# First mixer: the gated short convolution's products and sums move from VectorE to GpSimd, its chunks come in the order c, v, b, and the layer norm's schedule is renumbered

## The chip, the core and the metric

The kernel is one program on one core of a Trainium2 chip. The time is the device time of one execution in microseconds (us); the number that counts is the median of the runs. Engines are named as in the profile: PE is TensorE (PEld its weight loads), DVE is VectorE, ACT is ScalarE, POOL is GpSimd, SP is SyncE.

## What is computed

Two transformer-like blocks on 256 tokens of width 2048, all in float32. The change touches the first half of the first block only, the three mixers between the input product and the output product:

```python
u = rms_norm(x, norm_mix_pre) @ w_in                       # 2048 -> 3*768 (a) + 2*768 (b) + 512 (c)
b_gate, c_gate, v = split(u_a)
y_a = b_gate * causal_depthwise_conv(c_gate * v, conv_a_w) # 3 taps
y_b = silu(layer_norm(causal_depthwise_conv(val * sigmoid(gate), conv_b_w) + conv_b_bias))  # 31 taps
y_c = multiscale_pool(u_c)                                 # windows 2, 4, 8, 16, then a small product
y = concat([y_a, y_b, y_c]) @ w_out
```

Behind it come the norm, the gated MLP, and the second block (mLSTM, block attention, a merge, an MLP).

## The kernel before

Channels lie on partitions and the 256 tokens on the free axis. Every large product is made to float32 accuracy from three cheaper ones. A weight tile `raw` is split into a high part (ScalarE's copy, `split` at L1113, recorded as L1128) and a low part (VectorE's subtraction, `split` at L1757, recorded as L1752), and an activation likewise; TensorE then runs high by high, high by low and low by high (L692 to L694).

The work is counted in **pieces**. A piece is 1024 columns of split weights and 24 matmuls of 128x256. The first product is 68 pieces, numbers 0 to 67, four to a chunk of 256 output channels (`CHUNKS1`, L564 to L567, 17 chunks); pieces 68 to 99 are the output product (`MIXED` gives their order). Four slots hold split weights, so ScalarE may split piece n when TensorE is through with piece n-4 (`freed_by`, L479), VectorE follows ScalarE, and TensorE waits for VectorE's low part (L700).

Each engine runs its own instruction list in order, and everything else is hung on the piece numbers: after the split of piece n an engine does what `first_mixer(n)` gives it (L898 on TensorE, L1274 on ScalarE, L2006 on VectorE). `ends_1` (L501) calls `chunk_end_1(c, o)` when n is o pieces behind the last piece of chunk c. At o = 4 VectorE takes the chunk's sum out of PSUM (`take_whole`, L1784). For the short convolution a chunk "v" then brings, on VectorE, the product `cv` = c_gate * v at o = 4, four multiply-adds and the product with b_gate at o = 6 and the low part at o = 8; ScalarE makes the first tap at o = 5 and the high part at o = 7, where it waits for `a_mixed`. There are three such branches j = 0, 1, 2, of two 128-channel tiles each. With 4c+3 as last piece of chunk c, the chunks that end a branch have their last pieces 43, 55 and 67.

The 31 taps of the long convolution are 93 steps of two instructions (`tap_b`, L1906), spread evenly by VectorE over the pieces from `TAPS_FROM` on:

```python
TAPS_FROM, TAPS_OVER = 14, 59
TAP_END = [TAPS_FROM + (31 * j + 30) * TAPS_OVER // 93 for j in range(3)]   # 33, 52, 72
```

The layer norm needs all taps: `MEAN_SUM` is the piece ahead of which TensorE sums the channels (72, L909), VectorE centers and ScalarE squares behind their splits of piece 75, VectorE folds the squares, and TensorE sums them ahead of piece `VAR_SUM` (74, L803). Root, scale, affine and SiLU follow at numbers 77 to 81. A wait of TensorE at either sum stops the whole product.

GpSimd makes the trailing means for the pool mixer (`pool_tile`, L1661) when chunks 6 and 7 are out, and later sums of squares for the norms (L1700). It does nothing between.

Of the kernel before, what the change touches and what calls it, by code (L numbers as in the profile page):

```python
# [93 lines left out]
def build(nc, xT, params, consts, positions, w_in, w_out, w_up, w_down,  # L94
# [8 lines left out]
    ALU, ACT, AX = mybir.AluOpType, mybir.ActivationFunctionType, mybir.AxisListType  # L103
# [13 lines left out]
    with ctx:  # L117
# [134 lines left out]
        def sem(name):  # L252
# [159 lines left out]
        WARM = 7  # L412
        SUMMED_PAIRS = {0: 7, 1: 1, 2: 2, 3: 3, 4: 6}

        TAPS_FROM, TAPS_OVER = 14, 59
        TAP_END = [TAPS_FROM + (31 * j + 30) * TAPS_OVER // 93 for j in range(3)]
        MEAN_SUM, CENTER, SQUARE, VAR_SUM, VAR_FOLD, VAR_ROOT, VAR_SCALE, AFFINE, SILU = (
            TAP_END[2] + d for d in (0, 3, 3, 2, 3, 5, 5, 6, 7))

        ROUND = 1.5 * 2.0 ** 23  # L420
        PI_BELOW = 3.1415925
# [142 lines left out]

        CHUNKS1 = [(kind, j) for j in range(3) for kind in ("val", "gate")]
        CHUNKS1 += [("pool", j) for j in range(2)]
        CHUNKS1 += [(kind, j) for j in range(3) for kind in ("b", "c", "v")]  # L567
        COLUMN1 = {"b": 0, "c": 768, "v": 1536, "val": 2304, "gate": 3072, "pool": 3840}
        COLUMN2 = {"q": 0, "k": 1024, "v": 2048, "o": 3072, "aq": 4104, "ak": 5128, "av": 6152,
                   "gm": 7176, "ga": 9224}  # L570
# [541 lines left out]
        def _(act):  # L1112
# [100 lines left out]
            def chunk_end_1(c, o):  # L1213

                kind, j = CHUNKS1[c]
                if o == 5 and kind == "gate":
                    act.wait_ge(first_combined, c + 1)
                    nc.scalar.activation(tanh_b[:, :, :], tanh_b[:, :, :], ACT.Tanh, scale=0.5).then_inc(tanh_ready, 1)
                elif o == 5 and kind == "v":
                    act.wait_ge(cv_ready, j + 1)  # L1220
                    for t in range(2):
                        nc.scalar.activation(conv_a[:, t, :], cv[:, t, 2:2 + T], ACT.Copy,
                                             scale=P("conv_a_w", 12 + 2 * j + t)).then_inc(conv_a_started, 1)
                elif o == 7 and kind == "v":
                    act.wait_ge(a_mixed, j + 1)
                    nc.scalar.activation(act_split[:, 2 * j:2 * j + 2, 0:T], conv_a[:, :, :],
                                         ACT.Copy).then_inc(a_hi, 1)
# [425 lines left out]
        @block.gpsimd  # L1653
        def _(pool):
            nc.gpsimd.memset(glu[:, :, 0:30], 0.0).then_inc(cleared, 1)
            nc.gpsimd.memset(cv[:, :, 0:2], 0.0).then_inc(cleared, 1)
            nc.gpsimd.memset(pool_in[:, :, 0:16], 0.0).then_inc(cleared, 1)
            pool.wait_ge(cleared, 3)
            pool.wait_ge(small_loaded, 32)

            def pool_tile(g, done):  # L1661

                t, source = g % 2, pool_in[:, g % 2, :]
                for s in range(g + 1):
                    w, out = 1 << s, pool_sum[:, s % 2, :]
                    at_least(pool, pool_step, done)
                    nc.gpsimd.tensor_tensor(out[:, 2 * w - 1:16 + T], source[:, 2 * w - 1:16 + T],
                                            source[:, w - 1:16 + T - w], ALU.add).then_inc(pool_step, 1)
                    done, source = done + 1, out
                pool.wait_ge(pool_step, done)  # L1670
                w = 2 << g
                if t == 0:
                    at_least(pool, pool_summed, g // 2)

                nc.gpsimd.tensor_tensor(pooled[:, t, 0:16], source[:, 16:32], K("pool_first", 16 * g, 16), ALU.mult
                                        ).then_inc(pool_step, 1)
                nc.gpsimd.tensor_scalar(pooled[:, t, 16:T], source[:, 32:16 + T], 1 / w, None, ALU.mult
                                        ).then_inc(pool_step, 1)
                pool.wait_ge(pool_step, done + 2)
                nc.gpsimd.tensor_tensor(pooled[:, t, :], pooled[:, t, :], pool_in[:, t, 16:16 + T], ALU.subtract  # L1680
                                        ).then_inc(pool_step, 1)
                if t:
                    pool.wait_ge(pool_step, done + 3)
                    pool.sem_inc(pooled_ready, 1)
                return done + 3

            pool_done = 0
            for j in range(2):
                pool.wait_ge(first_combined, CHUNKS1.index(("pool", j)) + 1)
                for t in range(2):  # L1690
                    pool_done = pool_tile(2 * j + t, pool_done)

            def sum_squares(norm):

                at_least(pool, stat_summed, SUMMED_BEFORE[norm])
                for q in range(1, 8 if norm in PRE else 6):
                    pool.wait_ge(squares_ready, 8 * SUMMED[norm] + q + 1)
                    if q > 1:
                        pool.wait_ge(squares_added, ADDED_BEFORE[norm] + q - 1)
                    nc.gpsimd.tensor_tensor(square_sum[:, :, :],  # L1700
                                            square_sum[:, :, :] if q > 1 else squares[:, 0, :, :],
                                            squares[:, q % 2, :, :], ALU.add).then_inc(squares_added, 1)
                pool.wait_ge(squares_added, ADDED_BEFORE[norm] + (7 if norm in PRE else 5))
                nc.gpsimd.tensor_tensor(square_sum[:, 0, :], square_sum[:, 0, :], square_sum[:, 1, :], ALU.add
                                        ).then_inc(squares_added, 1)

            for norm in SUMMED:
                if norm == N_POST2:
                    pool.wait_ge(x_settled, 16)
                if norm in POST:  # L1710
                    sum_squares(norm)
                if norm == N_POST1:
                    pool.wait_ge(piece_used, USED_CREDIT + M1 + 2)
                    nc.gpsimd.memset(up_in[:, :, 0:2], 0.0).then_inc(cleared, 1)
                elif norm == N_PRE2:
                    pool.wait_ge(x_ready, 16 * (POST[N_POSTF1] + 1))
                    nc.gpsimd.memset(qk_in[:, :, 0:3], 0.0).then_inc(cleared, 1)
                    nc.gpsimd.memset(v_tok[:, :, T:T + 1], 1.0).then_inc(cleared, 1)
                    pool.wait_ge(piece_used, USED_CREDIT + W2 + 2)
                    nc.gpsimd.memset(k_in[:, :, 0:3], 0.0).then_inc(cleared, 1)  # L1720
# [3 lines left out]
        def _(dve):  # L1724
# [199 lines left out]
            def chunk_end_1(c, o):  # L1924
                kind, j = CHUNKS1[c]
                if o == 4:
                    out = {"val": val_b, "gate": tanh_b, "b": b_gate, "c": c_gate, "v": conv_a}.get(kind)
                    if kind == "pool":
                        at_least(dve, pooled_ready, j)
                        out = pool_in[:, :, 16:16 + T]  # L1930
                    else:
                        out = out[:, :, :]
                    take_whole(c, out)
                if kind == "gate" and o == 6:
                    dve.wait_ge(tanh_ready, j + 1)

                    stt(glu[:, 2 * j:2 * j + 2, 30:30 + T], tanh_b[:, :, :], 1.0, val_b[:, :, :], ALU.add, ALU.mult
                        ).then_inc(glu_ready, 1)
                elif kind == "v" and o == 4:
                    dve.wait_ge(first_combined, c + 1)  # L1940
                    tt(cv[:, :, 2:2 + T], c_gate[:, :, :], conv_a[:, :, :], ALU.mult).then_inc(cv_ready, 1)
                elif kind == "v" and o == 6:
                    for k in (1, 0):
                        for t in range(2):
                            dve.wait_ge(conv_a_started, 2 * j + t + 1)
                            if k == 0:
                                dve.wait_ge(vector_step, steps.all(but=1))
                            stt(conv_a[:, t, :], cv[:, t, k:k + T], P("conv_a_w", 6 * k + 2 * j + t),
                                conv_a[:, t, :], ALU.mult, ALU.add).then_inc(vector_step, steps.one())
                    dve.wait_ge(vector_step, steps.all())  # L1950
                    tt(conv_a[:, :, :], conv_a[:, :, :], b_gate[:, :, :], ALU.mult).then_inc(a_mixed, 1)
                elif kind == "v" and o == 8:
                    dve.wait_ge(a_hi, j + 1)
                    tt(act_split[:, 2 * j:2 * j + 2, T:2 * T], conv_a[:, :, :],
                       act_split[:, 2 * j:2 * j + 2, 0:T].bitcast(f32), ALU.subtract).then_inc(a_split, 1)
# [626 lines left out]
```

## Time and profile before

| | |
|---|---|
| median of 3 runs | 2436.34 us (2435.49 to 2437.22) |
| profiled execution | 2437.26 us |
| its span | 2435.5 us |
| busy, PE / DVE / ACT / POOL | 2414.1 / 1635.5 / 1190.6 / 59.3 us |
| TensorE clock granted, mean over the span | 0.998 of full |

The span is what the profiler saw between the first and the last instruction; the profiled execution took 1.76 us more than it. "Idle before" in a row is the time for which that engine stood still ahead of the instruction, and behind the arrow stands what ended it. A matmul's record overlaps the next one's, so the distance of starts, not the length of a record, is its cost. For VectorE's records too the next one starts up to 0.1 us ahead of the end shown.

### The profile page before, as it was taken

The page shows a single profiled execution, that of the slowest core. Times are in us where ns is not written, and L with a number is a line of the kernel's source. Part 1 is how long each engine was busy: PE and PEld are TensorE (multiplying, and loading weights), DVE is VectorE, ACT ScalarE, POOL GpSimd, SP SyncE. Part 2 cuts the span into 40 slices and gives each one's busy share as a digit, 9 for nine tenths or more (in the row PEclk, how much of TensorE's full clock was granted, in tenths as well). Part 3 has the DMA queues.
Part 4 walks back from the last instruction along what each step waited for, and adds up shares of the span by engine and source line. Part 5 has one row for each costly group of instructions (what it writes and reads, how often), then busy time and mean ns, then how long its engine had stood idle before and what let it go on. Part 6 is the DMA issues. An engine that isn't in the chain of part 4 may idle for free.

```text
span 2435.5 us, 48725 instructions
## 1 busy us (share of the span) xinstructions
PE 2414.1 (99%) x20658; PEld 2388.6 (98%) x20658; DVE 1635.5 (67%) x2097; ACT 1190.6 (49%) x1453; POOL 59.3 (2%) x57
## 2 busy tenths in 40 slices
PE   9999999999999999999999999999999999999999
PEld 9999999999999999999999999999999999999998
DVE  8998587765776577687777655554866555555554
ACT  6445655534554455665654444445543443444444
POOL 0300100000000000100000000001000000000001
PEclk9999999999999999999999999999999999999999
DMA  9565556555565555565555566655465655655552
GB/s 295 174 190 174 191 177 202 192 190 190 190 199 194 195 190 189 166 199 172 184 165 185 167 193 196 194 190 191 160 207 196 197 192 190 194 195 196 194 191 104
DMA packets 308076, 459.51 MB, mean 189 GB/s; under 512 B 14789, under 2 KB 156370, under 8 KB 307922
## 3 DMA queue, kind: packets, MB, share of 16 engines
q1 hardware_dynamic: 304112, 456.34, 57.8%
q8 instruction: 118, 1.93, 0.3%
q10 hardware_dynamic: 3810, 0.94, 0.2%
q14 instruction: 36, 0.29, 0.0%
HBM read 455.15 MB, written 2.11 MB: 188 GB/s over the span
## 4 chain that ended last, share of the span: by engine, by line
PE 82%; DVE 3%; ACT 1%; issue 1%; DMA 0%; DVEq 0%; ACTq 0%
PE ps L692 25%; PE ps L694 25%; PE ps L693 25%; PE ps L788 1%; DVE w_split L1752 1%; PE ps L786 1%; PE ps L789 1%; ACT w_split L1128 1%; PE ps L785 0%; DVE square_sum L1752 0%; PE ps L732 0%; PE ps L728 0%; PE ps L729 0%; DVE val_conv L1755 0%; DVE y L1752 0%
## 5 line engine op out<-in xcount | busy, mean ns | idle before, releaser
L1752 DVE TENSOR_TENSOR w_split<-raw,w_split 128x1024 fp32r<-128x1024 f32 (+1 forms) x856 | 1046.6, 1225 | 760.6 <-ACT w_split L1128 758.6
L1128 ACT ACTIVATE w_split<-raw 128x1024 fp32r<-128x1024 f32 x853 | 900.0, 1059 | 1064.5 <-PE ps L694 1014.5
L692 PE MATMUL ps<-h_split,w_split 128*128 128x256 f32 x3904 | 1083.6, 278 | 2.7 <-DVE w_split L1752 2.7
L694 PE MATMUL ps<-h_split,w_split 128*128 128x256 f32 x3904 | 1079.0, 276 | 0.0
L693 PE MATMUL ps<-h_split,w_split 128*128 128x256 f32 x3904 | 1079.0, 276 | 0.0
L692 PEld LDWEIGHTS ps<-h_split,w_split 128*128 128x128 f32 x3904 | 733.6, 188 | 4.2 <-DVE w_split L1752 3.4
L693 PEld LDWEIGHTS ps<-h_split,w_split 128*128 128x128 f32 x3904 | 732.9, 188 | 0.6
L694 PEld LDWEIGHTS ps<-h_split,w_split 128*128 128x128 f32 x3904 | 732.9, 188 | 0.0
L692 PE MATMUL ps<-act_split,w_split 128*128 128x256 f32 x2240 | 620.4, 277 | 1.0 <-DVE act_split L1755 0.6
L693 PE MATMUL ps<-act_split,w_split 128*128 128x256 f32 x2240 | 619.2, 276 | 0.0
L694 PE MATMUL ps<-act_split,w_split 128*128 128x256 f32 x2240 | 619.1, 276 | 0.0
L692 PEld LDWEIGHTS ps<-act_split,w_split 128*128 128x128 f32 x2240 | 421.2, 188 | 1.6 <-issue 1.0
L693 PEld LDWEIGHTS ps<-act_split,w_split 128*128 128x128 f32 x2240 | 421.3, 188 | 0.1
L694 PEld LDWEIGHTS ps<-act_split,w_split 128*128 128x128 f32 x2240 | 421.3, 188 | 0.0
L1755 DVE SCALAR_TENSOR_TENSOR conv_b<-glu,par,conv_b 128x256 f32<-128x256 f32 x180 | 79.7, 496 | 0.0
L692 PE MATMUL ps<-merged,w_split 128*128 128x256 f32 x256 | 70.9, 277 | 0.0
L694 PE MATMUL ps<-merged,w_split 128*128 128x256 f32 x256 | 70.7, 276 | 0.0
L693 PE MATMUL ps<-merged,w_split 128*128 128x256 f32 x256 | 70.7, 276 | 0.0
L1700 POOL TENSOR_TENSOR square_sum<-squares 128x512 f32<-128x512 f32 x4 | 7.0, 1759 | 2096.6 <-ACT squares L1141 2096.6
L788 PE MATMUL ps<-w_split,h_split 128*128 128x512 f32 x136 | 54.2, 404 | 0.0
L693 PEld LDWEIGHTS ps<-merged,w_split 128*128 128x128 f32 x256 | 48.1, 188 | 0.0
L692 PEld LDWEIGHTS ps<-merged,w_split 128*128 128x128 f32 x256 | 48.1, 188 | 0.0
(274 smaller groups left out, 1597.1 us busy)
## 6 DMA issues: line engine op xcount, KB each, us to landing
raw<-w_up SPq DMA_DIRECT2D x152, 1024.0 KB, 5.1
raw<-w_in SPq DMA_DIRECT2D x114, 1024.0 KB, 5.3
raw<-w_down SPq DMA_DIRECT2D x108, 1024.0 KB, 5.0
raw<-w_out SPq DMA_DIRECT2D x32, 1024.0 KB, 5.0
raw<-w_in SPq DMA_DIRECT2D x16, 512.0 KB, 5.1
raw<-w_branch_m SPq DMA_DIRECT2D x8, 1024.0 KB, 5.3
raw<-w_branch_a SPq DMA_DIRECT2D x8, 1024.0 KB, 5.2
outT<-x SPq DMA_DIRECT2D x7, 256.0 KB, 2.1
```

The costliest lines, as they stand in the source:

```text
L692: nc.tensor.matmul(out, hi[:, cols], rhs[:, k, 0:T], start=start, stop=False)
L693: nc.tensor.matmul(out, hi[:, cols], rhs[:, k, T:2 * T], start=False, stop=False)
L694: return nc.tensor.matmul(out, lo[:, cols], rhs[:, k, 0:T], start=False, stop=stop)
L786: last = nc.tensor.matmul(wide, high, pair[:, :, cols], start=False, stop=k == 15)
L788: nc.tensor.matmul(wide, high, pair[:, :, cols], start=k == 0, stop=False)
L789: last = nc.tensor.matmul(low_out, rest, pair[:, 0, cols], start=False, stop=k == 15)
L1128: nc.scalar.activation(split_home(n)[0], raw[:, slot, half:half + 1024], ACT.Copy).then_inc(hi_ready, 1)
L1700: nc.gpsimd.tensor_tensor(square_sum[:, :, :], square_sum[:, :, :] if q > 1 else squares[:, 0, :, :], squares[:, q % 2, :, :], ALU.add).th ...
L1752: return nc.vector.tensor_tensor(out, a, b, op)
L1755: return nc.vector.scalar_tensor_tensor(out=out, in0=a, scalar=scalar, in1=b, op0=op0, op1=op1)
```

## The change

The short convolution's products and sums are issued by GpSimd in a new function `first_branch`, for the three branches behind the trailing means. ScalarE keeps the third tap (the one without shift), which starts `conv_a`. GpSimd has one instruction for a product with a per-channel weight and another for a sum, so that one multiply-add becomes two instructions. The chunks of a branch come in the order c, v, b, so that the product `cv` can start one chunk earlier, and the branch's last piece number (43, 55, 67) is now that of b. VectorE keeps `take_whole` and the low part; ScalarE makes the first tap at o = 6 of v and the high part at o = 6 of b.

`TAPS_OVER` goes from 59 to 57: the same 186 tap instructions stand between pieces 14 and 70, and `TAP_END` is 32, 51, 70. `MEAN_SUM` is thereby 70, `CENTER` and `SQUARE` 73, and `VAR_SUM` 73, which is three pieces behind the mean and not two.

```diff
-        TAPS_FROM, TAPS_OVER = 14, 59
+        TAPS_FROM, TAPS_OVER = 14, 57
-            TAP_END[2] + d for d in (0, 3, 3, 2, 3, 5, 5, 6, 7))
+            TAP_END[2] + d for d in (0, 3, 3, 3, 3, 5, 5, 6, 7))
-        CHUNKS1 += [(kind, j) for j in range(3) for kind in ("b", "c", "v")]
+        CHUNKS1 += [(kind, j) for j in range(3) for kind in ("c", "v", "b")]
@@ scalar, chunk_end_1
-                elif o == 5 and kind == "v":
+                elif o == 6 and kind == "v":
                     act.wait_ge(cv_ready, j + 1)
-                elif o == 7 and kind == "v":
+                elif o == 6 and kind == "b":
                     act.wait_ge(a_mixed, j + 1)
@@ gpsimd
+            def first_branch(j, done):
+
+                pool.wait_ge(first_combined, CHUNKS1.index(("v", j)) + 1)
+                nc.gpsimd.tensor_tensor(cv[:, :, 2:2 + T], c_gate[:, :, :], conv_a[:, :, :], ALU.mult
+                                        ).then_inc(cv_ready, 1)
+                pool.wait_ge(cv_ready, j + 1)
+                for k in (1, 0):
+                    for t in range(2):
+                        product = pool_sum[:, t, 0:T]
+                        nc.gpsimd.tensor_scalar(product, cv[:, t, k:k + T], P("conv_a_w", 6 * k + 2 * j + t), None,
+                                                ALU.mult).then_inc(pool_step, 1)
+                    done += 2
+                    pool.wait_ge(pool_step, done)
+                    for t in range(2):
+                        pool.wait_ge(conv_a_started, 2 * j + t + 1)
+                        nc.gpsimd.tensor_tensor(conv_a[:, t, :], conv_a[:, t, :], pool_sum[:, t, 0:T], ALU.add
+                                                ).then_inc(pool_step, 1)
+                    done += 2
+                    pool.wait_ge(pool_step, done)
+                pool.wait_ge(first_combined, CHUNKS1.index(("b", j)) + 1)
+                nc.gpsimd.tensor_tensor(conv_a[:, :, :], conv_a[:, :, :], b_gate[:, :, :], ALU.mult
+                                        ).then_inc(a_mixed, 1)
+                return done
@@ vector, chunk_end_1
+                    if kind == "c":
+                        at_least(dve, cv_ready, j)
+                    elif kind == "b":
+                        at_least(dve, a_mixed, j)
-                elif kind == "v" and o == 4:
-                    dve.wait_ge(first_combined, c + 1)
-                    tt(cv[:, :, 2:2 + T], c_gate[:, :, :], conv_a[:, :, :], ALU.mult).then_inc(cv_ready, 1)
-                elif kind == "v" and o == 6:
-                    for k in (1, 0):
-                        for t in range(2):
...
-                            stt(conv_a[:, t, :], cv[:, t, k:k + T], P("conv_a_w", 6 * k + 2 * j + t),
-                                conv_a[:, t, :], ALU.mult, ALU.add).then_inc(vector_step, steps.one())
-                    dve.wait_ge(vector_step, steps.all())
-                    tt(conv_a[:, :, :], conv_a[:, :, :], b_gate[:, :, :], ALU.mult).then_inc(a_mixed, 1)
-                elif kind == "v" and o == 8:
+                elif kind == "b" and o == 8:
```

The instruction order shows the moves. On VectorE, in the program before, around the first branch (splits of pieces 47 to 51; L1752 with `w_split` is a split, `conv_b` are the long convolution's taps):

```order
L1752 TENSOR_TENSOR w_split_53<-raw,w_split_53 128x1024
L1752 TENSOR_TENSOR conv_a<-ps,pre_scale 128x512
L1752 TENSOR_TENSOR cv<-c_gate,conv_a 128x2x256
L1755 SCALAR_TENSOR_TENSOR conv_b<-glu,par,conv_b 128x256 x2
L1752 TENSOR_TENSOR w_split_50<-raw,w_split_50 128x1024
L1755 SCALAR_TENSOR_TENSOR conv_b<-glu,par,conv_b 128x256 x4
L1752 TENSOR_TENSOR w_split_51<-raw,w_split_51 128x1024
L1755 SCALAR_TENSOR_TENSOR conv_a<-cv,par,conv_a 128x256 x4
L1752 TENSOR_TENSOR conv_a<-conv_a,b_gate 128x512
L1755 SCALAR_TENSOR_TENSOR conv_b<-glu,par,conv_b 128x256 x2
```

And in the changed program on VectorE at the same pieces (its lines lie 27 further down):

```order
L1779 TENSOR_TENSOR w_split_53<-raw,w_split_53 128x1024
L1779 TENSOR_TENSOR b_gate<-ps,pre_scale 128x512
L1782 SCALAR_TENSOR_TENSOR conv_b<-glu,par,conv_b 128x256 x4
L1779 TENSOR_TENSOR w_split_50<-raw,w_split_50 128x1024
L1782 SCALAR_TENSOR_TENSOR conv_b<-glu,par,conv_b 128x256 x4
L1779 TENSOR_TENSOR w_split_51<-raw,w_split_51 128x1024
L1782 SCALAR_TENSOR_TENSOR conv_b<-glu,par,conv_b 128x256 x2
```

Product, multiply-adds and gate product are gone from VectorE, and the taps stand a little closer. On GpSimd the changed program has, behind the last trailing mean, three times this (the first branch):

```order
L1696 TENSOR_TENSOR cv<-c_gate,conv_a 128x2x256
L1702 TENSOR_SCALAR pool_sum<-cv,par 128x256 x2
L1708 TENSOR_TENSOR conv_a<-conv_a,pool_sum 128x256 x2
L1702 TENSOR_SCALAR pool_sum<-cv,par 128x256 x2
L1708 TENSOR_TENSOR conv_a<-conv_a,pool_sum 128x256 x2
L1713 TENSOR_TENSOR conv_a<-conv_a,b_gate 128x512
```

So a branch is ten GpSimd instructions in a chain for the six that left VectorE. On ScalarE at the end of the taps, before (`L1210` closes a pair of `conv_b`, `L1252` loads a table, `L1226` is the high part of the third branch, `L1248` the squares):

```order
L1210 ACTIVATE conv_b<-conv_b,par 128x256 x2
L1252 ACT_TABLE_LOAD
L1252 ACTIVATE root<-con 128x1
L1128 ACTIVATE w_split_52<-raw 128x1024
L1226 ACTIVATE act_split<-conv_a 128x2x256
L1128 ACTIVATE w_split_53<-raw 128x1024
L1248 ACTIVATE ln_squares<-conv_b 128x512 x3
```

and in the changed program:

```order
L1210 ACTIVATE conv_b<-conv_b,par 128x256 x2
L1252 ACT_TABLE_LOAD
L1252 ACTIVATE root<-con 128x1
L1128 ACTIVATE w_split_50<-raw 128x1024
L1128 ACTIVATE w_split_51<-raw 128x1024
L1226 ACTIVATE act_split<-conv_a 128x2x256
L1248 ACTIVATE ln_squares<-conv_b 128x512 x3
```

The numbers behind `w_split_` are slots (piece number modulo 4, plus 50), and show that all of it stands two pieces earlier; the high part, with its wait for GpSimd, is now directly ahead of the squares.

## Rows read from the trace of the kernel before

**Rows 1.** The page: busy time, share of the span, instructions.
```profile
PE 2414.1 (99%) x20658; PEld 2388.6 (98%) x20658; DVE 1635.5 (67%) x2097; ACT 1190.6 (49%) x1453; POOL 59.3 (2%) x57
```
**Rows 2.** Busy time by stretch: PE, PEld, DVE, ACT, POOL, clock, DMA share, GB/s.
```profile
40.00:60.00 20.00, 20.00 (x179) 20.00 (x178) 19.16 (x34) 8.89 (x9) 0.00 (x0) 1.00 0.70 218
72.00:88.00 16.00, 16.00 (x143) 16.00 (x143) 15.31 (x27) 6.89 (x7) 0.00 (x0) 1.00 0.63 198
150.00:180.00 30.00, 30.00 (x263) 29.89 (x262) 29.93 (x55) 11.78 (x15) 0.00 (x0) 1.00 0.63 193
220.00:225.00 5.00, 5.00 (x30) 4.95 (x29) 4.97 (x6) 2.29 (x5) 0.00 (x0) 0.66 0.35 120
```
**Rows 3.** Timeline of PE: the layer norm's two sums.
```profile
210.08 1.10 PE L909 MATMUL ps<-conv_b,con 128*128 128x256 f32 x4 [0.98 <-ACT conv_b L1210]
219.36 1.13 PE L803 MATMUL ps<-square_sum,con 128*128 128x256 f32 x4 [2.72 <-DVE square_sum L1752]
```
**Rows 4.** Timeline of DVE, the first branch: start, length, line, operation.
```profile
136.92 0.67 DVE L1752 TENSOR_TENSOR conv_a<-ps,pre_scale 128x512 f32<-128x512 f32 x1
137.63 0.69 DVE L1752 TENSOR_TENSOR cv<-c_gate,conv_a 128x512 f32<-128x512 f32 x1
138.24 0.88 DVE L1755 SCALAR_TENSOR_TENSOR conv_b<-glu,par,conv_b 128x256 f32<-128x256 f32 x2
...
141.75 1.22 DVE L1752 TENSOR_TENSOR w_split<-raw,w_split 128x1024 fp32r<-128x1024 f32 x1
142.89 1.66 DVE L1755 SCALAR_TENSOR_TENSOR conv_a<-cv,par,conv_a 128x256 f32<-128x256 f32 x4
...
145.19 0.88 DVE L1755 SCALAR_TENSOR_TENSOR conv_b<-glu,par,conv_b 128x256 f32<-128x256 f32 x2
```
**Rows 5.** Timeline of DVE: split of piece 64; last taps; centering.
```profile
185.67 1.22 DVE L1752 TENSOR_TENSOR w_split<-raw,w_split 128x1024 fp32r<-128x1024 f32 x1
...
208.12 0.88 DVE L1755 SCALAR_TENSOR_TENSOR conv_b<-glu,par,conv_b 128x256 f32<-128x256 f32 x2
208.91 1.22 DVE L1752 TENSOR_TENSOR w_split<-raw,w_split 128x1024 fp32r<-128x1024 f32 x1
...
237.84 1.23 DVE L1752 TENSOR_TENSOR w_split<-raw,w_split 128x1024 fp32r<-128x1024 f32 x1 [1.65 <-ACT w_split L1128]
```
**Rows 6.** Timeline of ACT: splits of pieces 67, 69 and 78.
```profile
187.38 1.06 ACT L1128 ACTIVATE w_split<-raw 128x1024 fp32r<-128x1024 f32 x1 [1.60 <-PE ps L694]
192.82 1.06 ACT L1128 ACTIVATE w_split<-raw 128x1024 fp32r<-128x1024 f32 x1 [1.60 <-PE ps L694]
...
224.95 1.06 ACT L1128 ACTIVATE w_split<-raw 128x1024 fp32r<-128x1024 f32 x1 [2.43 <-PE ps L694]
```
**Rows 7.** Timeline of POOL: the trailing means, and a later sum of squares.
```profile
91.20 1.50 POOL L1680 TENSOR_TENSOR pooled<-pooled,pool_in 128x256 f32<-128x256 f32 x1
92.78 0.70 POOL L1667 TENSOR_TENSOR pool_sum<-pool_in 128x271 f32<-128x271 f32 x1
93.56 0.70 POOL L1667 TENSOR_TENSOR pool_sum<-pool_sum 128x269 f32<-128x269 f32 x1
95.39 1.01 POOL L1677 TENSOR_SCALAR pooled<-pool_sum 128x240 f32<-128x240 f32 x1
261.97 1.85 POOL L1700 TENSOR_TENSOR square_sum<-square_sum,squares 128x512 f32<-128x512 f32 x1 [6.25 <-ACT squares L1141]
```
**Rows 8.** Timeline of DVE beside them.
```profile
90.89 1.21 DVE L1752 TENSOR_TENSOR w_split<-raw,w_split 128x1024 fp32r<-128x1024 f32 x1
92.02 1.74 DVE L1755 SCALAR_TENSOR_TENSOR conv_b<-glu,par,conv_b 128x256 f32<-128x256 f32 x2
93.69 1.65 DVE L1752 TENSOR_TENSOR w_split<-raw,w_split 128x1024 fp32r<-128x1024 f32 x1
95.26 0.99 DVE L1755 SCALAR_TENSOR_TENSOR conv_b<-glu,par,conv_b 128x256 f32<-128x256 f32 x2
...
261.45 1.22 DVE L1752 TENSOR_TENSOR w_split<-raw,w_split 128x1024 fp32r<-128x1024 f32 x1 [1.44 <-ACT w_split L1128]
```

More of the change, by code:

```diff
@@ L1691, in _ @@
                     pool_done = pool_tile(2 * j + t, pool_done)
+            def first_branch(j, done):
[20 more added lines that the diff above has]
+                return done
+            for j in range(3):
+                pool_done = first_branch(j, pool_done)
             def sum_squares(norm):
@@ L1938, in chunk_end_1 @@
                         ).then_inc(glu_ready, 1)
-                elif kind == "v" and o == 4:
-                    dve.wait_ge(first_combined, c + 1)
-                    tt(cv[:, :, 2:2 + T], c_gate[:, :, :], conv_a[:, :, :], ALU.mult).then_inc(cv_ready, 1)
-                elif kind == "v" and o == 6:
-                    for k in (1, 0):
-                        for t in range(2):
-                            dve.wait_ge(conv_a_started, 2 * j + t + 1)
-                            if k == 0:
-                                dve.wait_ge(vector_step, steps.all(but=1))
-                            stt(conv_a[:, t, :], cv[:, t, k:k + T], P("conv_a_w", 6 * k + 2 * j + t),
-                                conv_a[:, t, :], ALU.mult, ALU.add).then_inc(vector_step, steps.one())
-                    dve.wait_ge(vector_step, steps.all())
-                    tt(conv_a[:, :, :], conv_a[:, :, :], b_gate[:, :, :], ALU.mult).then_inc(a_mixed, 1)
-                elif kind == "v" and o == 8:
+                elif kind == "b" and o == 8:
                     dve.wait_ge(a_hi, j + 1)
```

## The prediction, made before the changed kernel ran

> **What bounds the kernel now.** I read the page first: PE is busy 2414.1 of 2435.5 us [rows 1], so the change can give back only what PE stands still, or runs slowly, near the first mixer. The busy time by stretch comes next. PE has no gap up to 180 us, but VectorE is as full as it: 29.93 of 30 us between 150 and 180 us, while it still had small gaps between 40 and 60 and between 72 and 88 us (0.84 and 0.69 us) [rows 2]. PE's timeline names the two places where VectorE's lateness reaches PE: the mean sum of the layer norm waited 0.98 us and the sum of squares 2.72 us [rows 3]. Between 220 and 225 us the granted clock was 0.66 [rows 2]; with levels of 2.4 and 1.2 GHz that is 3.4 us at the lower one, which did half the work, so 1.7 us lost behind the stop. Together the region costs 0.98 + 2.72 + 1.7 = 5.4 us. That is all there is to win here, 0.22%. What a measurement of this kernel can tell from no change is about 0.2%, 4.9 us.
>
> How little room VectorE has: it finished the split of piece 64 at 186.9 us [rows 5], and ScalarE was let on to piece 67, which means that PE was through with 63, at 187.4 us [rows 6]. Half a microsecond more on VectorE and PE would have waited there. A piece is (192.82 - 187.38) / 2 = 2.72 us [rows 6].
>
> **What leaves VectorE.** In one branch the product `cv` takes 138.24 - 137.52 = 0.72 us (137.52 is the start of `take_whole`, 136.92, and its 0.67 less the 0.07 by which records overlap) and the four multiply-adds with the gate product 145.19 - 142.89 = 2.30 us [rows 4]. That is 3.02 us a branch.
>
> **What comes to it.** It issues nothing new, but the two engines hold each other up, and this decides the case. GpSimd's 128x256 subtraction at 91.20 us stood until VectorE's split was over at 92.0 to 92.1 and ended at 92.70: 1.50 us for 0.70 us of work. On the other side two taps from 92.02 took 1.74 us, where two take 0.88 [rows 8, 4], and the split at 93.69 took 1.65 instead of 1.22: each GpSimd two-input instruction of about 256 columns cost VectorE 0.43 us [rows 7, 8]. GpSimd's one-input product of 240 columns cost it 0.99 - 0.88 = 0.11 us [rows 7, 8]. A 512-column one has no row against a busy VectorE. Its bounds are 0.43, the price of half its size, and 1.15 us, its own length once VectorE's split was over (261.97 + 1.85 - 261.45 - 1.22) [rows 7, 8]. It is 0.45 us longer than the 0.70 of half the size, so I take 0.43 + 0.45 = 0.88.
>
> The branch on GpSimd is two of 512, four sums of 256 and four one-input products: 2 x 0.88 + 4 x 0.43 + 4 x 0.11 = 3.9 us. Some of it will fall beside VectorE's reads of PSUM (one `take_whole` in four pieces, 0.6 of 10.9 us) and cost nothing; I take 3.6. VectorE is thus not relieved: 3.0 us leave and 3.6 come back as waiting.
>
> The Trainium skill (SBUF — State Buffer, section "Who interferes with whom") says that an instruction of VectorE with two SBUF inputs contends with one of GpSimd that reads SBUF, and that whoever issues first gets the shared port pair "for the whole instruction". The subtraction that stood until the split was over agrees with the first half. The 0.11 us beside a one-input product of 1.01 us does not agree with the second. What it would make of the time is a rival below.
>
> **When the last tap is done.** Before, it was at 208.9 us [rows 5], behind the split of piece 72. In the changed order there stands ahead of it: two splits less (2 x 1.14 = 2.3 us, the distance 142.89 - 141.75 in [rows 4]), one `take_whole` less (0.60), three `cv` less (2.16) and two branches' sums less (4.60): 9.7 us. Added are two branches of waiting, 7.2 us, and of the third what runs until then, one of 512, two or three sums and the one-input products: 2.4 us. That is 9.6 us. The last tap stays at 208.8 us. The closer taps move work forward into VectorE's gaps of 1.5 us before 88 us; it may find 0.7 us there, and it loses as much when ScalarE, held by `a_mixed`, splits late. I count both as nothing.
>
> **What PE loses then.** The mean sum started 1.2 us behind the last tap (208.9 to 210.08) [rows 3, 5], so again at 210.0. But it now stands ahead of piece 70. PE was ready for piece 72 at 210.08 - 0.98 = 209.1, and for piece 70 two pieces earlier, at 203.7 us. It loses 6.3 us instead of 0.98, some of it already in waits for splits of pieces between 44 and 69, for VectorE is late there too. The sum of squares then comes at its old distance: the two sums were 219.36 - 210.08 = 9.28 us apart [rows 3], which is the length of the chain center, square, fold. PE now fills it with three pieces, 8.16 us, and the sum itself, 0.9. The wait of 2.72 us goes.
>
> The tail behind it gets tighter. VectorE's split of piece 81 was over at 239.07 us [rows 5], 19.7 us behind the sum of squares. Root, table, affine and SiLU now stand two numbers lower, so this is what piece 79 waits for. ScalarE's wait of 2.43 us for slow PE [rows 6] mostly goes, say 1.9, which makes 17.8 us. PE gets to piece 79 after the sum and six pieces, 0.9 + 16.3 = 17.2 us. That is a new wait of 0.6 us, up to 1.5 if ScalarE gains less; I take 1.0. The granted clock may fall again; it did after a stop of 2.72 us, and the loss is now in several pieces. I take half of 1.7 us.
>
> Sum: 6.3 + 0 + 1.0 + 0.9 = 8.2 us where there were 5.4, so 2.8 us more. On the profiled execution's 2437.26 us that is 2440.1. The median of the runs lay 0.9 us below the profiled one, so the forecast for the median is 2439.2 us, 0.12% above 2436.34, within what can be told from no change. The new waits in the lists themselves cost nothing by this: VectorE's for `cv_ready` and `a_mixed` of the branch before are met a chunk ahead. ScalarE's wait for `a_mixed` has the splits of later pieces queued behind it, and VectorE and PE wait for those. GpSimd's chain is some 14 us (2 x 1.2 + 4 x 1.0 + 4 x 0.7 us of work and about 5 us of standing behind VectorE) for the 16.3 us between the take of v and the high part six pieces on. Beyond the region every stage is as it was.
>
> **Rivals.**
> - *GpSimd costs VectorE little.* If the waiting were half of 9.6 us, the last tap would come 4.8 us earlier, PE would lose 1.5 at the mean and 1.0 in the tail, 2.5 instead of 5.4: 2433.4 us. If it were nothing, VectorE would be held by ScalarE's splits at about 200 us, the mean would not wait, and the gain would be 4.4 to 5.4 us: 2431 to 2432. The PSUM reads speak for it, the rows 7 and 8 against it. Chance of a gain over 0.2%: 0.07.
> - *GpSimd costs VectorE more than the rows of the means say (the other side).* If a sum costs 0.55 us, which is the split's worst case, a 512 its full 1.15 us, and hardly one falls beside a PSUM read, a branch costs 2 x 1.15 + 4 x 0.55 + 4 x 0.13 = 5.0 us. The last tap comes at 212.6, PE loses 10.1 at the mean, 1.5 in the tail and 1.7 by the clock, 13.3 instead of 5.4: 2444.2. This is slower from about 2441.2 on, that is from 4.4 us a branch. VectorE has no gap to hide it in. Chance 0.27.
> - *VectorE stands for the whole length of each GpSimd instruction.* By the lengths in the rows a branch then costs 2 x 1.15 + 4 x 0.70 + 4 x 1.01 = 9.1 us, less a little for PSUM reads 8.4, which is 4.8 us more than forecast for each of two and a half branches, 12 us: 2451 [rows 7]. Against it stands the one-input row, 0.11 us for 1.01. Chance 0.04. By the rule of the Trainium skill cited above this is what would happen.
> - *GpSimd's chain is too long.* If the product with a per-channel weight, for which there is no row (the rows have a constant), took 3 us and not 1, the chain would be 22 us and ScalarE would stand 6 us at `a_mixed` in each branch, of which four slots of weights hide some 2: about 12 us more, 2451. From 16 us on it decides. Chance 0.05.
> - The forecast, a price near the rows: 0.57, between 2434 and 2441 us.
>
> The range over these is 2433.2 to 2445.5 us. Faster by over 0.2% 0.07, within 0.57, slower 0.36.
>
> **What would show it.** In the trace after: taps and splits of VectorE lengthened between about 125 and 210 us in three groups, with VectorE's busy time there no smaller than before; L909 at 209 to 211 us with the largest wait in the region; no wait, or one under 0.5 us, at the sum of squares; a wait of 0.5 to 1.5 us for a split some six pieces behind it; POOL busy 35 to 45 us more. It is wrong if the taps between 125 and 210 us keep their 0.40 us, if L909 starts before 207 us, or if PE's first waits for splits lie before 130 us.

## The result: 0.25% slower

The changed kernel takes 2442.26 us (median of 9 runs, 2441.5 to 2443.31), the one before 2436.22 us (9 runs). The ratio is 1.0025, 95% interval 1.0016 to 1.0034, which is 6.0 us with 3.9 to 8.3 for its bounds. The forecast was 2439.2: the right direction and half the size. It lay on the near side of the 0.2% that was set as "no change"; the measurement lies just past it, and its interval includes it.

The page of the changed kernel, as [rows 1]:

```profile
PE 2416.4 (99%) x20658; PEld 2389.6 (98%) x20658; DVE 1640.0 (67%) x2079; ACT 1190.9 (49%) x1453; POOL 97.5 (4%) x87
```

VectorE issues 18 instructions fewer and is 4.5 us *longer* busy. POOL is 38 us longer busy, as forecast (35 to 45). Busy time by stretch in the changed kernel, the answer to [rows 2]:

```profile
120.00:150.00 30.00, 28.21 (x244) 27.84 (x244) 30.00 (x44) 11.84 (x13) 12.67 (x10) 1.00 0.49 146
150.00:180.00 30.00, 29.61 (x253) 29.02 (x251) 30.00 (x47) 11.78 (x15) 13.25 (x10) 1.00 0.60 186
180.00:212.00 32.00, 28.21 (x241) 27.76 (x240) 32.00 (x50) 11.19 (x13) 11.24 (x9) 1.00 0.54 184
```

Between 150 and 180 us VectorE is busy all the time, as before, but with 47 instructions for 55. PE, which had no gap up to 180 us, now has 1.8 us of them between 120 and 150 already.

The first branch on VectorE, to be held against [rows 4, 8]. Two taps alone take 0.88 us, four 1.66, a split 1.21:

```profile
127.47 1.91 DVE L1782 SCALAR_TENSOR_TENSOR conv_b<-glu,par,conv_b 128x256 f32<-128x256 f32 x2
129.31 1.21 DVE L1779 TENSOR_TENSOR w_split<-raw,w_split 128x1024 fp32r<-128x1024 f32 x1
130.44 2.03 DVE L1782 SCALAR_TENSOR_TENSOR conv_b<-glu,par,conv_b 128x256 f32<-128x256 f32 x4
132.39 1.77 DVE L1779 TENSOR_TENSOR w_split<-raw,w_split 128x1024 fp32r<-128x1024 f32 x1
134.08 2.59 DVE L1782 SCALAR_TENSOR_TENSOR conv_b<-glu,par,conv_b 128x256 f32<-128x256 f32 x4
136.59 1.21 DVE L1779 TENSOR_TENSOR w_split<-raw,w_split 128x1024 fp32r<-128x1024 f32 x1
137.73 1.83 DVE L1782 SCALAR_TENSOR_TENSOR conv_b<-glu,par,conv_b 128x256 f32<-128x256 f32 x2
...
141.22 2.71 DVE L1782 SCALAR_TENSOR_TENSOR conv_b<-glu,par,conv_b 128x256 f32<-128x256 f32 x4
```

And what GpSimd did beside it, as [rows 7]:

```profile
127.64 1.46 POOL L1696 TENSOR_TENSOR cv<-c_gate,conv_a 128x512 f32<-128x512 f32 x1 [13.97 <-DVE conv_a L1779]
129.21 3.04 POOL L1702 TENSOR_SCALAR pool_sum<-cv,par 128x256 f32<-128x256 f32 x2
132.33 2.42 POOL L1708 TENSOR_TENSOR conv_a<-conv_a,pool_sum 128x256 f32<-128x256 f32 x2
134.85 1.99 POOL L1702 TENSOR_SCALAR pool_sum<-cv,par 128x256 f32<-128x256 f32 x2
136.93 2.35 POOL L1708 TENSOR_TENSOR conv_a<-conv_a,pool_sum 128x256 f32<-128x256 f32 x2
141.44 1.40 POOL L1713 TENSOR_TENSOR conv_a<-conv_a,b_gate 128x512 f32<-128x512 f32 x1 [2.16 <-DVE b_gate L1779]
```

Going down the first of these two lists, VectorE's records are longer by 1.03 (beside the 512-column product), 0.37 (one-input products), 0.56 (a sum), 0.93 (a sum and one-input products), 0.95 (two sums) and 1.05 us (the gate product): 4.9 us of waiting for this branch, which took 3.02 us of work away. The second branch cost 4.7 us, and the third 3.8 us until the last tap. From 124 us to the last tap the excess of all records of VectorE that are longer than others of their kind is 13.3 us, in 29 instructions. The first row of GpSimd shows when the two meet: it starts at 127.64 us, 0.1 us behind the end of `take_whole` for v (126.87 to 127.56), because that is what releases it.

PE at the two sums, as [rows 3]:

```profile
212.76 1.13 PE L909 MATMUL ps<-conv_b,con 128*128 128x256 f32 x4 [2.99 <-ACT conv_b L1210]
...
222.10 1.02 PE L803 MATMUL ps<-square_sum,con 128*128 128x256 f32 x4
```

The mean sum stands ahead of piece 70, for which PE would have been ready at 203.7 us. It comes at 212.76, 9.1 us later; 3.0 us of it is the wait in the row, and by the distances of starts 5.4 us more were lost at five splits and one `act_split` on the way. The sum of squares waits for nothing. Behind it there is one wait of 0.33 us for a split (at 239.8 us), and the granted clock did not fall in this stretch. PE opens the product behind the second norm (L728) at 301.13 us, and before at 296.91:

```profile
296.91 0.36 PE L728 MATMUL ps<-h_split,early_hi 128*128 128x256 f32 x1 [2.12 <-ACT h_split L1181]
```

```profile
301.13 0.36 PE L728 MATMUL ps<-h_split,early_hi 128*128 128x256 f32 x1 [2.12 <-ACT h_split L1181]
```

The region thus cost 4.2 us more than before. The spans differ by 5.0 us. The last 0.8 us can't be put down to the change: from this start to the end it is 2138.6 us before and 2139.3 after, and in the traces of the experiments, where this part of the kernel is the same, it is anything from 2137.0 (e5) to 2139.6 us (e4).

### The profile page after: what moved, and what is told of

Same layout as the page of the kernel before. It is cut to its first block, busy times and chain, and to the rows that moved or that the text cites. A ratio compares the mean times of both kernels' runs of the same rounds, so it can differ in the third digit from the quotient of the medians.

```text
span 2440.5 us, 48736 instructions
## 1 busy us (share of the span) xinstructions
PE 2416.4 (99%) x20658; PEld 2389.6 (98%) x20658; DVE 1640.0 (67%) x2079; ACT 1190.9 (49%) x1453; POOL 97.5 (4%) x87
## 4 chain that ended last, share of the span: by engine, by line
PE 82%; DVE 3%; issue 1%; ACT 1%; DMA 0%; DVEq 0%; ACTq 0%
PE ps L692 25%; PE ps L693 25%; PE ps L694 25%; PE ps L788 1%; DVE w_split L1779 1%; PE ps L786 1%; PE ps L789 1%; PE ps L785 0%; ACT w_split L1128 0%; DVE square_sum L1779 0%; PE ps L728 0%; PE ps L729 0%; PE ps L732 0%; DVE val_conv L1782 0%; DVE y L1779 0%
## 5 line engine op out<-in xcount | busy, mean ns | idle before, releaser
L1782 DVE SCALAR_TENSOR_TENSOR conv_b<-glu,par,conv_b 128x256 f32<-128x256 f32 x180 | 92.0, 566 | 0.0
```

The lines of the kernel that those rows point to most:

```text
L1782: return nc.vector.scalar_tensor_tensor(out=out, in0=a, scalar=scalar, in1=b, op0=op0, op1=op1)
```

## The experiments

Every kernel is compared with the kernel before, run on the same chip beside it (its medians there: 2436.88 us for e1 to e4, 2437.14 for e5 to e8).

Where these medians are compared with the changed kernel's, it is by the distance of each from the kernel before beside it.

Theory A is the prediction's: VectorE and GpSimd stand behind each other when both work on SBUF, and the branch costs VectorE more in waiting than it saves in work. Theory B is that the renumbered schedule costs, since it asks for the mean two pieces earlier.

**e1: the schedule alone.**

```diff
 # the kernel before
-        TAPS_FROM, TAPS_OVER = 14, 59
+        TAPS_FROM, TAPS_OVER = 14, 57
-            TAP_END[2] + d for d in (0, 3, 3, 2, 3, 5, 5, 6, 7))
+            TAP_END[2] + d for d in (0, 3, 3, 3, 3, 5, 5, 6, 7))
```

> The kernel before with only the two numbers of the schedule changed (taps over 57 pieces, sum of squares three pieces behind the mean); the short convolution stays on VectorE in the order b, c, v. Theory A (the shared port: GpSimd's branch hands VectorE about 4.9 us of waiting for 3.0 us of work): the schedule alone is not what costs. The last tap comes at 208.9 - 2.3 (two splits) - 0.6 (a take) - 0.7 (the third cv) = 205.3 us, the mean sum at 206.5 where PE is ready at 203.7, so 2.8 us lost; the third branch's multiply-adds now stand between mean and centering, so the sum of squares may wait up to 2.6 us; tail 1.0 us. 3.8 to 8 us lost against 5.4 before: 2434.5 to 2439. Theory B (the earlier mean is what costs, whatever GpSimd does): as slow as the change, 2441 to 2443.

Measured: 2437.23 us, ratio 1.0002 (0.9993 to 1.0011). Its waits of PE between 120 and 260 us (total, times, longest):

```profile
PE ps L803 <- DVE square_sum L1752: 1.8, 1, 1.8
PE ps L692 <- DVE w_split L1752: 1.1, 1, 1.1
PE ps L909 <- ACT conv_b L1210: 0.2, 1, 0.2
```

The mean sum came at 205.21 us, 1.3 us earlier than the 206.5 expected. PE opened the product behind the second norm at 296.93 us, where it was 296.91 before. The schedule by itself costs nothing that can be measured, and gains nothing: with the multiply-adds of the third branch between mean and centering, the sum of squares still waits 1.8 us. Theory B falls.

**e2: the move alone.**

```diff
 # the changed kernel
-        TAPS_FROM, TAPS_OVER = 14, 57
+        TAPS_FROM, TAPS_OVER = 14, 59
-            TAP_END[2] + d for d in (0, 3, 3, 3, 3, 5, 5, 6, 7))
+            TAP_END[2] + d for d in (0, 3, 3, 2, 3, 5, 5, 6, 7))
```

> The changed kernel with the old schedule (taps over 59 pieces, sum of squares two pieces behind the mean): the move to GpSimd and the order c, v, b alone. Theory A: last tap at 208.9 - 2.2 - 4.6 + 4.9 + 4.9 + 3.8 = 215.7 us, mean sum at 216.9 where PE is ready at 209.1, 7.8 us lost, then the wait of 2.7 us at the sum of squares and the slow clock of 1.7 us: 12.2 against 5.4, so 2443 us. Theory B: 2434 to 2437, as before or faster, since VectorE has 9 us less to issue.

Measured: 2443.65 us, ratio 1.0028 (1.0017 to 1.0038). The last tap ended at 216.9 us where 215.7 was expected, and the mean sum was at 217.99, ahead of piece 72:

```profile
217.99 1.29 PE L909 MATMUL ps<-conv_b,con 128*128 128x256 f32 x4 [3.09 <-ACT conv_b L1210]
```

PE was ready for that at 209.1 us before, so it lost 8.9 us. The sum of squares waited 0.6 us and not the 2.7 expected; the clock did fall behind the mean sum (0.85 granted from 216 to 220 us, 0.73 from 220 to 224), as expected. The move carries the whole loss: 6.8 us over the kernel before, where the whole change has 6.0. The intervals do not separate the two, so that nothing can be claimed for the schedule of the change.

**e3: the sum of squares a piece later, and nothing else.**

```diff
 # the kernel before
-            TAP_END[2] + d for d in (0, 3, 3, 2, 3, 5, 5, 6, 7))
+            TAP_END[2] + d for d in (0, 3, 3, 3, 3, 5, 5, 6, 7))
```

> The kernel before with only the sum of squares one piece later (75, three behind the mean at 72). Both theories: the mean waits its 1.0 us as before, the chain of 9.3 us is filled by three pieces, so the waits of 2.7 us and the slow clock (1.7 us) go, and a wait of 0.6 to 1.0 us comes in the tail: 2.0 us lost against 5.4, 2432.9 us. If the slow clock or the tail eats it, 2435 to 2436.

Measured: 2433.38 us, ratio 0.9985 (0.9976 to 0.9994). PE's waits were 1.0 us at the mean sum and 0.6 us at a split in the tail:

```profile
210.43 1.10 PE L909 MATMUL ps<-conv_b,con 128*128 128x256 f32 x4 [1.00 <-ACT conv_b L1210]
```

The waits are as expected, and the clock did not fall in this region; it fell at the second norm instead (0.57 from 294 to 298 us), behind a stop of 2.12 us that was there before too without a fall. PE opened the product behind that norm at 293.77 us, 3.1 us earlier than before. This part of the change was worth having: 3.5 us under the kernel before, the lowest median of the kernels here that compute the whole.

**e4: GpSimd's instructions cut short.** Number, order and waits are kept, and each of the thirty works on 16 columns, so that most of the short convolution is left out (`cv` is cleared whole at the start instead of its first two columns).

```diff
 # the changed kernel
+                nc.gpsimd.tensor_tensor(cv[:, :, 2:10], c_gate[:, :, 0:8], conv_a[:, :, 0:8], ALU.mult
...
+                        product = pool_sum[:, t, 0:16]
+                        nc.gpsimd.tensor_scalar(product, cv[:, t, k:k + 16], P("conv_a_w", 6 * k + 2 * j + t), None,
...
+                        nc.gpsimd.tensor_tensor(conv_a[:, t, 0:16], conv_a[:, t, 0:16], pool_sum[:, t, 0:16], ALU.add
...
+                nc.gpsimd.tensor_tensor(conv_a[:, :, 0:8], conv_a[:, :, 0:8], b_gate[:, :, 0:8], ALU.mult
```

> The changed kernel with GpSimd's thirty instructions of the branches kept in number, order and waits, but cut to 16 columns each (so that part of the first mixer is not computed). Theory A: a 16-column instruction has cost VectorE nothing in the rows of before, so the taps keep 0.40 us, the last tap comes at about 200 us, held by ScalarE's splits, the mean sum waits under 0.5 us, and with 0.3 to 1.0 us in the tail 5.4 us shrink to about 1: 2431 to 2432 us. Theory B, or the waits on semaphores as the cost: no gain against the changed kernel, 2440 to 2442.

Measured: 2431.70 us, ratio 0.9979 (0.9970 to 0.9988). The taps beside GpSimd's first branch, and the mean sum:

```profile
127.45 0.88 DVE L1782 SCALAR_TENSOR_TENSOR conv_b<-glu,par,conv_b 128x256 f32<-128x256 f32 x2
128.24 1.23 DVE L1779 TENSOR_TENSOR w_split<-raw,w_split 128x1024 fp32r<-128x1024 f32 x1
129.38 1.67 DVE L1782 SCALAR_TENSOR_TENSOR conv_b<-glu,par,conv_b 128x256 f32<-128x256 f32 x4
```

```profile
203.50 1.02 PE L909 MATMUL ps<-conv_b,con 128*128 128x256 f32 x4
```

They keep their length, the last tap ends at 198.9 us, the mean sum waits for nothing (203.50 us, where 203.7 was worked out as the time at which PE is ready) and PE has no wait at all in the region. What made the change slow is how many columns GpSimd works on, and neither its thirty instructions nor their waits on semaphores, nor the order c, v, b, which e4 has too. Whether reads or writes count, e4 does not separate, for both are cut. This is also the whole gain that the change could have brought: 5.2 us.

**e5 and e6: which of the instructions.** e5 cuts only the twelve one-input products to 16 columns, e6 only the eighteen two-input instructions, as in e4; each leaves out a part of the short convolution.

```diff
 # the changed kernel, e5
-                        product = pool_sum[:, t, 0:T]
-                        nc.gpsimd.tensor_scalar(product, cv[:, t, k:k + T], P("conv_a_w", 6 * k + 2 * j + t), None,
+                        product = pool_sum[:, t, 0:16]
+                        nc.gpsimd.tensor_scalar(product, cv[:, t, k:k + 16], P("conv_a_w", 6 * k + 2 * j + t), None,
```

> The changed kernel with the twelve one-input products of GpSimd cut to 16 columns, the two-input instructions full (part of the first mixer is then wrong in value, not in length). By the changed kernel's trace a two-input instruction costs VectorE 0.5 (256 columns) or 1.05 us (512) and a one-input one 0.2. Theory A: 0.8 us a branch goes, the last tap comes about 2 us earlier (209.7), the median is 2440.2 us. If the number and length of GpSimd's instructions counted and not their reads: no change, 2442.

Measured: 2439.58 us, ratio 1.0008 (0.9999 to 1.0018); VectorE's lengthening up to the last tap fell from 13.3 to 11.3 us, as expected. The last tap and the mean sum came only 1.0 us earlier (211.75 us) and not 2, but in this execution the first branch also began 0.9 us later (its first lengthened tap at 128.33 us, for 127.47).

> The changed kernel with GpSimd's eighteen two-input instructions cut to 16 columns and the one-input products full. Theory A: 4.1 of the 4.9 us a branch go, the rest is hidden by the 3.1 us that VectorE stood idle between 180 and 210 us with all of them cut, so no wait at the mean sum and 2431.8 us, as with all cut. If the port were held for the whole of a one-input instruction (1.0 us each): last tap 6 us later than that, PE loses some 4 us, 2436.

Measured: 2432.08 us, ratio 0.9979 (0.9970 to 0.9988); the lengthening is 2.1 us in 12 instructions, 0.17 each, and PE has no wait. GpSimd and VectorE in e6:

```profile
128.76 3.39 POOL L1702 TENSOR_SCALAR pool_sum<-cv,par 128x256 f32<-128x256 f32 x2
```

```profile
130.02 1.95 DVE L1782 SCALAR_TENSOR_TENSOR conv_b<-glu,par,conv_b 128x256 f32<-128x256 f32 x4
131.90 1.21 DVE L1779 TENSOR_TENSOR w_split<-raw,w_split 128x1024 fp32r<-128x1024 f32 x1
```

For 3.4 us of two one-input products on GpSimd the four taps from 130.02 took 0.3 us more than their 1.66, and the split beside their end took none. So of the 13.3 us some 11 are from the two-input instructions and 2 from the one-input ones, and the two parts add up. The one-input products write as many columns as the sums do and cost 0.2 us for 0.5, so that it is not the writes of GpSimd that cost the most; that it is the reads of its second input is the reading left, and no run varies them alone. The rival in which VectorE stands for the whole length of each instruction falls: twelve products of about 1 us would have cost 12 us and cost 2. The Trainium skill (SBUF — State Buffer, section "Who interferes with whom") has the shared port pair held for the whole instruction. For GpSimd's two-input instructions most of the length is paid here (1.03 of about 1.15 us, an estimate from [rows 7, 8], and 0.5 of 0.7); for its one-input ones it is not (0.2 of about 1.0 us).

**e7: two of the first taps on ScalarE, on top of e3.**

```diff
 # e3; scalar, first_mixer
+                for j in (1, 2):
+                    if n == TAPS_FROM + 31 * j * TAPS_OVER // 93:
+                        act.wait_ge(glu_ready, j + 1)
+                        for t in range(2 * j, 2 * j + 2):
+                            nc.scalar.activation(conv_b[:, t, :], glu[:, t, 0:T], ACT.Copy,
+                                                 scale=P("conv_b_w", t)).then_inc(tap_started, 1)
 # vector, tap_b
+                if k == 0 and j:
+                    dve.wait_ge(tap_started, 2 * j)
+                    return
```

> The kernel before with the sum of squares one piece later, and the first of the 31 taps of the second and third pair of tiles made on ScalarE (four 256-column copies with a weight, at pieces 33 and 53), which has nothing in common with VectorE's port. VectorE has four products of 0.26 us less ahead of the last tap, 1.06 us, so the wait of 1.0 us at the mean sum goes: 2432.4 us. If ScalarE's extra 0.9 us make splits late: no gain, 2433.4.

Measured: 2434.19 us, ratio 0.9986 (0.9977 to 0.9995), the same as e3 within the intervals. The wait at the mean sum was 0.7 us for 1.0. VectorE itself waited for ScalarE's tap:

```profile
158.06 0.88 DVE L1762 SCALAR_TENSOR_TENSOR conv_b<-glu,par,conv_b 128x256 f32<-128x256 f32 x2 [0.64 <-ACT conv_b L1290]
```

So 0.64 of the 1.06 us went there. The forecast of 2432.4 us is missed: no gain over e3 can be measured.

**e8: the third branch behind the last tap.**

```diff
 # the changed kernel; gpsimd, first_branch
+                if j == 2:
+                    pool.wait_ge(taps_done, 3)
 # scalar, first_mixer: the third branch's first tap at n == 74, its high part at n == 79
 # vector, first_mixer: its low part at n == 79
```

> The changed kernel with GpSimd's third branch started only when the last tap is done (ScalarE's part at pieces 74 and 79, VectorE's low part at 79). Theory A: the 3.8 us that the third branch cost VectorE ahead of the last tap go, so the mean sum comes 3.8 us earlier (209.0) and PE loses 5.3 there; the branch's waiting falls into the layer norm's chain and the tail instead, where it costs 1 to 2 us: 2439 to 2440.5 us. If it only moves the cost: 2442.

Measured: 2437.92 us, ratio 1.0004 (0.9995 to 1.0014): 0.8 us over the kernel before, where the change has 6.0. That is below both expectations. VectorE's lengthening up to the last tap was 9.5 us, 3.8 less, and the mean sum came at 209.12 us, where 209.0 was expected. The waits of PE between 120 and 260 us:

```profile
PE ps L692 <- DVE w_split L1789: 3.8, 4, 1.4
```

Behind the mean, PE waited only at a split at 236.4 us, 0.8 us; at this place it waited 0.6 us in e3 and 1.1 us in e1, where GpSimd does nothing, so that the deferred branch shows no cost of its own to PE. VectorE did wait there: three products of 128x512 took 2.67 us for 1.90 in the changed kernel, and a split 1.75 for 1.21, 1.3 us in all. The branch costs PE about nothing where VectorE has slack, and its full price where VectorE is what PE is about to wait for.

## Why the prediction came out as it did

- *What bounds, and what there is to win: right.* 5.4 us were said to be all; e4 and e6 gained 5.2 and 5.1.
- *The mechanism: right.* The move does not relieve VectorE, because what leaves it as work comes back as waiting, and the earlier mean sum puts the rest on PE. e2, e4 and e8 show it from three sides.
- *The size of the waiting: the term that was wrong.* A branch was put at 3.6 us and is 4.9 (the first) and 4.7 (the second); of the third, 2.4 us were to fall ahead of the last tap and 3.8 did, for all four of its sums ran before it and not two or three. Each part was low: a sum 0.43 for 0.5, a 512-column product 0.88 for 1.04, a one-input one 0.11 for 0.2. The 0.43 was the price in two records, while the trace before had two splits at 1.76 us, 0.55 over the 1.21 of one alone; [rows 8] do not show them:

```profile
106.59 1.76 DVE L1752 TENSOR_TENSOR w_split<-raw,w_split 128x1024 fp32r<-128x1024 f32 x1
...
110.53 1.76 DVE L1752 TENSOR_TENSOR w_split<-raw,w_split 128x1024 fp32r<-128x1024 f32 x1
```

  The 0.3 us taken off for VectorE's reads of PSUM was wrong in kind: the take out of PSUM is what starts GpSimd, so its product always meets the taps behind the take, never the take. Until the last tap this makes 13.3 us and not 9.6. The rival "more than the rows of the means say" had 5.0 us a branch, and the mean sum 10.1 us late; measured are 4.9 and 9.1, nearer to it than to the forecast.
- *The last tap.* 208.8 was forecast, with 9.7 us less ahead of it, and 211.8 came. The 3.7 us of additional waiting would have made 212.5. The other 0.7 us fit the gaps before 88 us, whose use the prediction set off against a loss that did not come: between 40 and 88 us VectorE's gaps fell from 1.5 to 0.6 us, and from 88 to 212 us it was never idle.
- *The sum of squares: right.* No wait, 9.34 us behind the mean sum (9.28 before).
- *The tail: the right place, too much.* 1.0 us was taken, 0.33 us came.
- *The clock: half of 1.7 us was charged, and it did not fall there,* in spite of stops of 1.36 and 2.99 us. In e2 it fell behind a stop of 3.09 us, in e3 behind one of 2.12 us. Which stop is followed by a fall can't be told from its length in these traces. Whether a stop like that costs 1.7 us more stays open.
- *The sum.* 9.1 + 0.3 = 9.4 against 5.4 is 4.0 us, and the traces show 4.2 in the region. The forecast had 2.8 in all. The medians differ by 6.0 with an interval from 3.9, so that between 4.2 and 6.0 nothing can be claimed. That the measured time falls in the stated range, 2433.2 to 2445.5 us, owes as much to the range's width as to the sum: the sum gave half of the loss.
- *The chances.* "No change" (2434 to 2441 us) had 0.57 and "slower" 0.36. The 2442.26 us lie past 2441.2, in the part of the rival with the higher price, which had 0.27. With the worst price in the trace (0.55 for a sum) as the central one, the forecast would have been at the border, where the result is.
- *GpSimd's chain: harmless, as said.* It took 15.2 us for the first branch (127.64 to 142.84) and 15.8 and 15.1 for the others, just under the 16 from which it was to decide, though one-input products took up to 2.1 us each.
- *The signs.* The lengthened taps in three groups, VectorE's busy time, the largest wait at L909 and POOL's 38 us came as listed. L909 started at 212.76 us, past the 209 to 211 given, and the wait in the tail was 0.33 us for 0.5 to 1.5. None of the signs of being wrong came.

## What to carry to other kernels

Work moved from a full VectorE to GpSimd is not gone: multiply GpSimd's two-input instructions by what they cost VectorE in this kernel (0.5 us for 256 columns of float32, 1.04 for 512; a one-input product of 256 columns cost 0.2) before counting what leaves, and take the worst of the rows as the price, since the engines meet at every instruction when VectorE has no gap. Put such work where VectorE has slack, not ahead of the point where others wait for it. And try the cheap half of a change by itself: one number of the schedule gave 3.5 us, and the rest of the change hid it. These prices were measured beside VectorE's two-input multiply-adds and splits; beside other instructions they may differ.

## What the hardware showed that was not expected

- GpSimd's product with a per-channel weight varies widely in length beside a busy VectorE. The twelve of 16 columns took 8.07 us together in e5 and 15.21 us in e4, and the twelve of 256 columns 17.21 us in the changed kernel. Two of 16 columns took from 0.80 us (e5) to 3.39 us (e4):

```profile
165.02 0.80 POOL L1702 TENSOR_SCALAR pool_sum<-cv,par 128x16 f32<-128x16 f32 x2
```

```profile
162.50 3.39 POOL L1702 TENSOR_SCALAR pool_sum<-cv,par 128x16 f32<-128x16 f32 x2
```

- The longer ones cost VectorE nothing: in e4 its taps and splits kept their length to within 0.05 us beside all of them. That GpSimd stood behind VectorE's instructions meanwhile is likely from the subtraction at 91.20 us [rows 7, 8], but no run separates it.

- VectorE's multiply-add that reads PSUM and one SBUF operand was not lengthened before. Two of them took 0.87 us beside a GpSimd subtraction, as long as two of them at 121.44 us in the changed kernel with GpSimd idle. The taps behind them, with two SBUF operands, took 1.55 us for 0.88 (GpSimd had more sums until 111.20 us):

```profile
108.27 0.87 DVE L1755 SCALAR_TENSOR_TENSOR act_split<-ps,par,act_split 128x256 fp32r<-128x256 f32 x2
109.06 1.55 DVE L1755 SCALAR_TENSOR_TENSOR conv_b<-glu,par,conv_b 128x256 f32<-128x256 f32 x2
```

```profile
107.34 1.50 POOL L1667 TENSOR_TENSOR pool_sum<-pool_in 128x271 f32<-128x271 f32 x1
```
